# Half-block steps, half-width units, paired norms, a longer ring, x loaded late, and four first loads on ScalarE's queue, in a two-layer decoder trunk on eight cores

**Profiler page.** How to read it: one execution, slowest core, us unless ns; L and a number is a source line. 1 busy time by engine, 2 the same in 40 slices (tenths; PEclk the granted TensorE clock), 3 DMA queues, 4 the chain that set the end, 5 groups by cost and what they waited for, 6 DMA issues and landing times.

```text
span 416.0 us, 6798 instructions; the slowest of 8 cores (410.2 to 416.0 us)
## 1 busy us (share of the span) xinstructions
PE 394.7 (95%) x2874; PEld 255.2 (61%) x2874; DVE 161.5 (39%) x377; ACT 112.8 (27%) x159; POOL 76.1 (18%) x89
## 2 busy tenths in 40 slices
PE   5999999999989989999999999999999799999955
PEld 5898799999679968746534444543366463334311
DVE  1785599931896799223120101000124933100000
ACT  3691941513721543444302010000011030011000
POOL 1004026530074557200000000000005910000000
PEclk9799999999989999999999999999999969999999
DMA  7999998142683142999999999999999999999992
GB/s 149 321 286 341 327 342 308 45 161 102 210 291 106 25 177 102 290 323 329 340 345 342 344 346 329 321 347 347 340 338 338 345 341 314 344 348 344 346 356 97
DMA packets 20094, 115.96 MB, mean 279 GB/s; under 512 B 2592, under 2 KB 3584, under 8 KB 8416
## 3 DMA queue, kind: packets, MB, share of 16 engines
q1 hardware_dynamic: 19776, 115.13, 82.2%
q10 hardware_dynamic: 288, 0.39, 0.5%
HBM read 115.25 MB, written 0.26 MB: 278 GB/s over the span
## 4 chain that ended last, share of the span: by engine, by line
PE 76%; DMA 12%; DVE 6%; POOL 2%; ACT 2%; issue 1%; SPq 0%; DVEq 0%; ACTq 0%; POOLq 0%
PE ps L1012 18%; PE ps L833 10%; PE ps L1224 10%; PE ps L834 10%; PE ps L835 10%; PE ps L1019 9%; DMA xg_raw<-w_all 8%; PE ps L849 4%; DVE w_lo L1357 3%; DMA kn<-amask_d 2%; POOL taps_pool L613 2%; DMA ring<-w_all 2%; PE ps L962 1%; ACT w_hi L634 1%; PE ps L949 1%; DVE c_acc L1534 1%
## 5 line engine op out<-in xcount | busy, mean ns | idle before, releaser
L833 PE MATMUL ps<-w_hi,xg 128*128 128x512 f32 (+1 forms) x204 | 84.1, 412 | 3.3 <-DVE w_lo L1357 3.3
L834 PE MATMUL ps<-w_hi,xg 128*128 128x512 f32 (+1 forms) x204 | 81.5, 399 | 0.0
L835 PE MATMUL ps<-w_lo,xg 128*128 128x512 f32 (+1 forms) x204 | 81.3, 399 | 0.0
L833 PEld LDWEIGHTS ps<-w_hi,xg 128*128 128x128 f32 (+1 forms) x204 | 52.1, 255 | 8.9 <-issue 4.2
L834 PEld LDWEIGHTS ps<-w_hi,xg 128*128 128x128 f32 (+1 forms) x204 | 52.2, 256 | 4.7
L835 PEld LDWEIGHTS ps<-w_lo,xg 128*128 128x128 f32 (+1 forms) x204 | 52.0, 255 | 5.1
L1357 DVE TENSOR_TENSOR w_lo<-ring,w_hi 128x2048 fp32r<-128x2048 f32 x19 | 43.2, 2286 | 24.6 <-ACT w_hi L634 24.5
L613 POOL TENSOR_TENSOR taps_pool<-cT,vecs 128x992 f32<-128x992 f32 x5 | 13.5, 2733 | 146.1 <-ACT cT L788 145.7
L634 ACT ACTIVATE w_hi<-ring 128x2048 fp32r<-128x2048 f32 x19 | 36.2, 1910 | 10.1 <-PE ps L835 10.1
L583 POOL TENSOR_TENSOR kn<-kn,qkg 128x128 f32<-128x128 f32 (+1 forms) x13 | 21.6, 1664 | 54.8 <-DVE kn L1373 54.8
L1501 DVE SCALAR_TENSOR_TENSOR h<-ps,rstd,sil 128x256 f32<-128x256 f32 (+4 forms) x10 | 4.7, 512 | 56.3 <-PE ps L1012 49.8
(11 more groups left out here) (231 smaller groups left out, 540.3 us busy)
## 6 DMA issues: line engine op xcount, KB each, us to landing
ring<-w_all SPq DMA_DIRECT2D x42, 1024.0 KB, 15.8
w_raw<-w_all SPq DMA_DIRECT2D x23, 1024.0 KB, 25.7
xg_raw<-w_all SPq DMA_DIRECT2D x16, 1024.0 KB, 27.3
extra<-w_all SPq DMA_DIRECT2D x7, 1024.0 KB, 28.3
ring<-w_all SPq DMA_DIRECT2D x9, 768.0 KB, 28.5
xT<-xT_d SPq DMA_DIRECT2D x8, 256.0 KB, 8.7
ring<-w_all SPq DMA_DIRECT2D x8, 256.0 KB, 8.8
ht_raw<-w_all SPq DMA_DIRECT2D x2, 1024.0 KB, 31.9
```

Source lines behind the costliest of these rows:

```text
L833: pe.matmul(o, x_hi, hi, start=first, stop=False)
L834: pe.matmul(o, x_lo, hi, start=False, stop=False)
L835: return pe.matmul(o, x_hi, lo, start=False, stop=last)
```

**Old kernel.**

| what | value |
|---|---|
| time, median of 3 runs | 421.55 us (419.33 to 422.07) |
| profiled execution, its own time | 417.76 us |
| its span (first to last instruction, slowest core, 2) | 416.0 us |
| spans of the eight cores | 410.2 to 416.0 us |
| TensorE busy | 394.7 us (95%) |
| VectorE, ScalarE, GpSimd busy | 161.5, 112.8, 76.1 us |
| moved by DMA | 115.96 MB, 279 GB/s over the span |

**Computes.**

```python
# layer 0
h = rms_norm(x, ab_norm_g)
proj = h @ ab_w_in                       # 1024 x 5632: u, gv, and q, k, v of three groups
a = gelu(proj[..., :1024]); u, v = a[..., :512], a[..., 512:]
a_out = chunked_spatial_gating(u, layer_norm(v, ...), sgu_w, sgu_bias)
q, k = rope(rms_norm(q, q_g[g])), rope(rms_norm(k, k_g[g]))    # per head of 64
b_out = merged dilated attention over three (window, rate) groups, 8 heads
x = x + concat([a_out, b_out]) @ ab_w_out
x = x + swiglu(rms_norm(x), w_gate0, w_up0, w_down0)
# layer 1
x = x + mixer_cd(rms_norm(x, cd_norm_g), ...)  # conv of 31 taps with LayerNorm, short gated conv
x = x + swiglu(rms_norm(x), w_gate1, w_up1, w_down1)
```

**Change tried.**

- **Half blocks.** TensorE now takes all tiles of a block through the first half of the rows, then all through the second (STEPS). The block order is v1, gv, u, k1, v0, q1, q2, q0, k2, k0, v2, so that the three q tiles follow one another.
- **Units.** The split buffer holds four units of 1024 columns (half chunks) in place of three chunks. A unit can be split once the unit four before it is used up. `units_at` says at which step the four units of the next block are split.
- **Norms by pairs.** NORM_AT and TURN_AT place the norms and transposes by hand; two tiles share one chain of `rsqrt` on 16 columns, so 7 chains serve 13 tiles.
- **Banks.** Later tiles rotate over five PSUM banks (0, 1, 2, 3, 7).
- **Ring.** The memory saved (16 KB a partition in w_parts, 16 KB in w_raw) and other overlays make a ring of 11 slots; gate_raw takes the place of p_raw and, unlike it, is reused during the projections. w_raw now has four slots. After the projections there are 24 slots.
- **x late.** x_own and x_halo are loaded near the end of the projections; x3 is now x_own itself.
- **First pieces.** The four weight pieces of chunk 0 are issued by ScalarE as its first instructions, ahead of its table load; SyncE no longer issues them.
- **Scores.** Those of heads 0 and 1 are computed ahead of the last half tile; the attention mask is issued when the third last k tile is copied.

```diff
-BLOCKS = [("v", 1), ("gv", 0), ("u", 0), ("k", 1), ("v", 2), ("q", 1), ("q", 2), ("k", 2), ("q", 0), ("k", 0), ("v", 0)]
+BLOCKS = [("v", 1), ("gv", 0), ("u", 0), ("k", 1), ("v", 0), ("q", 1), ("q", 2), ("q", 0), ("k", 2), ("k", 0), ("v", 2)]
...
+STEPS = [(t, half) for b in range(1, len(BLOCKS)) for half in range(2) for t, x in enumerate(TILES) if x[0] == b]
...
+NORM_AT = [K1, K1, K1 + 2, K1 + 2, Q0 - 1, Q0 - 1, Q0, K2, K2, K2 + 2, K2 + 2, K0, K0]
+TURN_AT = [K1 + 4, K1 + 5, K1 + 6, K1 + 7, Q0 + 3, Q0 + 4, Q0 + 6, K2 + 4, K2 + 5, K2 + 7, K2 + 8, K0 + 4, K0 + 5]
...
-RING = 8
+RING = 11
 EXTRA = 7
-SPLITS = 3
+FROM_ACT = 4
+UNITS, UNIT = 4, CHUNK // 2
...
-            w_hi = alloc(split, "w_hi", [P, SPLITS, CHUNK], F32R)
-            w_lo = alloc(split, "w_lo", [P, SPLITS, CHUNK], F32R)
-        w_raw = alloc(ctx, "w_raw", [P, 2, SPLITS, CHUNK])
+            w_parts = alloc(split, "w_parts", [P, UNITS, 2, UNIT], F32R)
+        w_raw = alloc(ctx, "w_raw", [P, UNITS, CHUNK])
...
+            for k in range(FROM_ACT):
+                act.dma_start(raw(0)[:, k * W:(k + 1) * W],
...
+            def split_hi(u):
+                act.wait_ge(*raw_ready(u // 2))
+                act.wait_ge(*unit_free(u))
+                act.activation(part_of(0, u), raw_unit(u), ACT.Copy).then_inc(hi_ready, 1)
...
+            for s, (t, half) in enumerate(STEPS):
+                project_half(t, half)
+                for x in turned_at(s):
                     turn_kq(x)
...
+                if s == len(STEPS) - 2:
+                    pe.wait_ge(tr_used, len(KQ_TILES))
+                    scores(0)
+                    scores(1)
...
             for c in range(4, N_CHUNKS):
                 chunk(c)
+                if raw_slot(c) == S_RAW + 1 and before_in_slot(c) is None:
+
+                    sp.wait_ge(kq_scaled, len(KQ_TILES))
+                    for e in range(2):
+                        load(x_own[OWN * e:OWN * e + OWN], xres_d[HALO:Q, W * e:W * e + W], xres_loaded)
```

More of the change, by code:

```diff
@@ L70, with step_of, last_step @@
 T_U = T_GV[-1] + 1
-T_MIX = T_U + 5
-T_A = T_MIX + 2
-def first_of_block(t):
-    return TILES[t][3] == 0
+STEPS = [(t, half) for b in range(1, len(BLOCKS)) for half in range(2) for t, x in enumerate(TILES) if x[0] == b]
+def step_of(kind, g, a, half):
+    return STEPS.index((next(t for t, x in enumerate(TILES) if x[1:] == (kind, g, a)), half))
+def last_step(b, half):
+    return max(s for s, (t, h) in enumerate(STEPS) if TILES[t][0] == b and h == half)
+K1, K2, K0, Q0 = (step_of(*x, 1) for x in (("k", 1, 1), ("k", 2, 1), ("k", 0, 1), ("q", 0, 0)))
+NORM_AT = [K1, K1, K1 + 2, K1 + 2, Q0 - 1, Q0 - 1, Q0, K2, K2, K2 + 2, K2 + 2, K0, K0]
+TURN_AT = [K1 + 4, K1 + 5, K1 + 6, K1 + 7, Q0 + 3, Q0 + 4, Q0 + 6, K2 + 4, K2 + 5, K2 + 7, K2 + 8, K0 + 4, K0 + 5]
+MIX_AT = last_step(3, 1)
+A_AT = MIX_AT + 3
 def last_of_block(t):
@@ L186 @@
 FULL = {}
-for _t in range(len(TILES)):
-    if last_of_block(_t):
-        FULL[2 * TILES[_t][0] + 1] = ("proj_done", _t + 1)
+for _c in range(C_OUT):
+    FULL[_c] = unit_used(2 * _c + 1)
 for _j in range(len(F0_BLOCKS)):
@@ L235, in build @@
         ident = alloc(ctx, "ident", [P, P])
-        x_own = alloc(ctx, "x_own", [P, W])
-        x_halo = alloc(ctx, "x_halo", [P, D // 4])
         quad = alloc(ctx, "quad", [P, P])
@@ L322, in build @@
-            y_out = alloc(late, "y_out", [P, W])
+            with ExitStack() as out_row:
+                y_out = alloc(out_row, "y_out", [P, W])
+            cT = alloc(late, "cT", [P, 4, Q])
+            yT = alloc(late, "yT", [P, 4, Q])
+            c_acc = alloc(late, "c_acc", [P, 4, OWN])
+            with ExitStack() as turned1:
+                h1T = alloc(turned1, "h1T", [P, NF // 2, P])
+            with ExitStack() as conv:
+                taps_dve = alloc(conv, "taps_dve", [P, OWN, C_TAPS])
@@ L424, in free_after, with turned_at, normed_at, units_at @@
             return act_evac, ACT_TILES.index(t) + 1
-        def turned_at(t):
-            return [x for x in KQ_TILES if min(x + 3, len(TILES) - 1) == t]
-        TR_A = sum(t <= T_A - 3 for t in KQ_TILES)
+        def turned_at(s):
+            return [t for i, t in enumerate(KQ_TILES) if TURN_AT[i] == s]
+        def normed_at(s):
+            return [t for i, t in enumerate(KQ_TILES) if NORM_AT[i] == s]
+        def units_at(s):
+            t, half = STEPS[s]
+            b = TILES[t][0]
+            if s != last_step(b, half) or b + 1 == len(BLOCKS):
+                return []
+            return [4 * (b + 1) + 2 * half, 4 * (b + 1) + 2 * half + 1]
+        TR_A = sum(s <= A_AT for s in TURN_AT)
         def tr_kq(t):
@@ L886, in project_first @@
                 tiles = tiles_of(kind, g)
-                hi, lo = parts(0, 0, W)
+                hi, lo = parts(0, 0)
                 pe.wait_ge(xh_ready, 1)
@@ L1399, in _ @@
                     v.tensor_tensor(sq_sum[:], sq_sum[:], sq[:, k % 2, :], ALU.add).then_inc(sq_added, 1)
-            split_lo(FIRST)
-            split_lo(FIRST + 1)
+            for u in range(4, 7):
+                split_lo(u)
             v.wait_ge(stat_ready, 1)
```

362 lines of the change are left out of this document (172 added, 190 removed).

**Outcome.** The edit saved 2.8% of the run time.

The changed kernel takes 409.17 us, the median of the runs, against 421.50 us for the kernel before on the same chip: a ratio of 0.9715, with a 95% interval of 0.966 to 0.977.

A forecast was written before the change was run, and what follows sets the result against it. The DMA was taken to set the end, beside a busy TensorE. Core 2: 416.0 - 5.9 - 3.6 - 1.5 - 1.3 + 0.6 = 404.3; plus 1 and 1.76, 407.1, or -10.7 against 417.76; from the median 421.55, 411, range 405 to 417.

The forecast's parts named there:

- The end, -5.9: Second feed-forward's last chunks: the larger ring lands weights earlier, ending 5.9 us of waiting; bounds 0 to -5.9.
- The ledger: Count of weights left behind the issue at 218.14: 58 MiB at 3.10 us each, so the last land at 398.
- the slack of 5.7 us: At the end: last weights land at 398, TensorE without waits would want them at 403.7.
- Rival 1: The end stays bound by weights: 416 with half the lead gone (chance 0.18), 421 with all gone (0.05).
- That a microsecond saved in the projections comes back at the end: Kernel before: the DMA sets the end, so time saved in the projections alone returns as waiting for weights there.
- rival 1's worst case: All the lead at the end is lost and the projections' gain swallowed: 421, no change; chance 0.05.
- The two waits for low parts and the fall of the clock, -3.6 and -1.5: Projections: TensorE's two waits for VectorE go, -3.6 us, and the clock's fall behind the first, -1.5 us.
- rival 2: Projections: the three q tiles in a row starve, GpSimd's rotations included; 425 at chance 0.06, 413 to 416 at 0.13.
- The first pieces on ScalarE's queue, -1.3: Start: ScalarE issues the first weight pieces about 0.9 us earlier; gain 1.3 us, between 0 and 3.4.
- Scores ahead, +0.6: Projections' end: a 0.22 us wait goes, but TensorE waits for one evacuation, 0.69 us; +0.6, bounds 0 to +1.
- The slowest of eight, +1: Whole span: gains differ from core to core, so 1 us is added to core 2's sum, giving 405.3.
- the cases inside the range: Outcomes within 405 to 417, with the main case of 409 to 413 at 0.48; some 0.15 left out.

The follow-up runs named there:

- e6: Changed kernel with three of its eleven ring slots never used: 414.3 us, 0.9916 of the kernel before.
- e12: Changed kernel with six of its eleven ring slots opened only at the projections' end: 422.8 us, 1.0008 of the kernel before.
- e3: Changed kernel with three of its eleven ring slots opened only behind the projections: 408.4 us, 0.9721 of the kernel before.
- e4: Kernel before with 36 warm-up products in place of 21: 418.6 us, 0.9983 of the kernel before.
- e5: Kernel before with only its first four weight pieces moved to ScalarE's queue: 418.4 us, 0.9999 of the kernel before.
- e8: Changed kernel with the first two heads' scores behind the last half tile, not ahead of it: 407.4 us, 0.9743 of the kernel before.
- e7: Changed kernel with the norms of k and q done one by one instead of by pairs: 409.1 us, 0.9787 of the kernel before.
- e1: Changed kernel with the first four weight pieces back on SyncE's queue: 407.6 us, 0.9708 of the kernel before.
- e11: Changed kernel with first pieces on SyncE's queue, scores behind the last half tile and 32 warm-up products: 408.7 us, 0.9669 of the kernel before.
- e2: Changed kernel with 36 warm-up products in place of 21: 409.0 us, 0.9726 of the kernel before.

**Why the prediction was right, and where not.**

The forecast was 411 us in 405 to 417, faster; 409.2 was measured. By its steps, on core 2, where the sum gave 404.3 and the span is 404.0:

- **The end, -5.9: right for this core, with a wrong account of the slack.** 5.95 us here, 5.4 as a mean over the cores, and no wait is left. The cause was right in kind (more bytes landed before the rate becomes the limit: e6 and e12 bring the waits back, e3 does not). The ledger had the last weights land at 398, and they did at 398.8 on core 2. But TensorE wants them at 399.0 now and not at 403.7, as it is 4.7 us ahead. The prediction said that the slack of 5.7 us holds also when both start earlier; by e6 it is 2.4, and 1.2% less rate in the third session uses most of that up. Rival 1 therefore lay closer than its 0.23 sounds. The prediction counted "12 unsplit chunks in place of 8" at the end of the projections; e3, with nine there, is as good, as the pauses behind them (share 0.75 from 165 to 180) fill the rest.
- **That a microsecond saved in the projections comes back at the end, in the kernel before: wrong, as far as the traces show.** e4 and e5 don't test it, since what they changed at the start had shrunk to half or to nothing by 54 us. e6 does, beside e5: the first turn came 3.3 us sooner, both kernels waited for weights at the end, and the span was 3.1 shorter. The transfers move with the projections, as their slots come free by what TensorE and VectorE do; the prediction took the date of the last transfer for fixed. The sum did not use this step, since it added all terms, but rival 1's worst case did (421, all gains swallowed): e6 waits for weights nearly as long as the kernel before and still has 2.6 us less of mean span in the same session.
- **The two waits for low parts and the fall of the clock, -3.6 and -1.5: right.** Both waits are gone on all eight cores, and the clock is 1.00 from 70 to 165 us. On core 2 the stretch from the row sums to the first turn shrank by 4.7 - 0.7 = 4.0 us, where the forecast was 3.6 + 1.5 - 0.6 = 4.5 and, with the scores' price as e8 has it, 3.6 + 1.5 - 1.15 = 3.95. The fall behind the first wait stood only on cores 1, 2, 4 and 5, so as a mean it is worth half. Which of the half blocks, the units and the new order ended the two waits, no run tells apart; the pairs were not needed for it (e7). The prices of the new operations: the low part 1282 ns as a mean and 1226 in the median (forecast 1220), the high part 1058 (1050). The pairs save VectorE 10.1 us of small steps (e7; forecast 11). Its twenty low parts grew from 45.8 us (43.2, and 2.6 for the one from p_raw) to 50.5, more than the forecast 3. The fear of rival 2 has not come: GpSimd's first step has a median of 466 ns in place of 2372, and TensorE waits 0.3 us for it once. The Trainium skill ("SBUF — State Buffer", Who interferes with whom) has GpSimd and VectorE share a port pair under a lock; the trace agrees as far as the worst case goes, 4582 ns beside two low parts of 2.3 us, 1482 ns beside the halves.
- **The first pieces on ScalarE's queue, -1.3, bounds 0 to -3.4: the step that failed most.** It has the other sign, and it lies outside its bounds: +2.2 us at the first product and +1.4 in the mean span (after against e1; 1.5 and 1.3 inside e1's session). The step took ScalarE's earlier issue as a gain and the shared engines as its only price. It left out that x, not the weights, would then be waited for: seven pieces were in flight by 2.2 us, and the first of x, which had landed at 4.5 where SyncE issued alone, landed at 10.0. The Trainium skill ("DMA: Bandwidth & Descriptors", Issuing engines are not separate DMA queues) says that a second issuing engine saves only sequencer time; the 0.9 us at most that I drew from it was closer than 1.3, though of the wrong sign too. What it says of the shared engines the runs show, the nine pieces of e1 being issued no later than here. On core 2 the first product did come 0.36 us sooner, which hides the miss in a comparison of that core alone.
- **Scores ahead, +0.6, bounds 0 to +1: right in sign, too small.** The wait is 0.78 us, the exchange costs 1.15 by e8, just outside the bounds.
- **The slowest of eight, +1: too small.** The slowest is 3.2 us above core 2. In the changed kernel little behind the start absorbs a late start, so its spread (8.6 to 11.5 us) stands in the spans (402.6 to 407.2): core 4, the first to start, is the shortest, core 5, the last, the longest. Against that stands the luck of the final store, -1.3 on core 2, that no step had.

So the sum, -11.7, meets core 2's -12.0 with other parts: -5.95, -4.0, -0.7 at this core's start and -1.3 of luck in the store. That it meets it at all is luck too: core 2 was the slowest before and gained most, and the mean of the eight cores fell by 7.9. The time itself hides two errors of opposite sign. The profiled executions differ by 417.76 - 409.08 = 8.7 us where 10.7 was forecast, 2.0 too much; and the forecast started from the median of 421.55, 3.8 above the profiled execution, while after the two agree. So 409.2 came out 1.8 us under 411. The chances of the cases inside the range add to 0.89, not to the 0.85 that was said.

**What to carry to other kernels.**

When TensorE consumes faster than weights arrive, the end is set by how many bytes have landed when the DMA becomes the bound. Keep that as a number (MB by a fixed time): here it orders after, e3, e6, before and e12 by their waits for weights (0.0, 0.0, 4.2, 4.7 and 10.2 us). But count it also from the event that frees the slots, and not only from the start: where slots come free by what the compute engines do, a saving ahead of that event can move the transfers too and be kept, even in a kernel that waits for weights at its end (e6 beside e5). Follow a saving through the trace before it is called absorbed at the end; in e4 it was gone by 54 us, in e11 by 36. And a second issuing queue is worth nothing when what it brings is not what is waited for last; look at which operand would be late next.

**What had not been expected of the hardware.**

- Two engines issued nine pieces of 256 KB no sooner than one did (by 6.97 and 7.05 us, core 5). SyncE's first two issues of x and ScalarE's first three took 0.40 to 0.45 us each, the next one on each queue 2.46 and 2.44; in e1 the first five took 0.41 to 0.43. From issue to landing the pieces took 9.4 us in the median, of x and of weights alike, and 6.7 and 6.8 with SyncE alone.
- GpSimd's first step of a rotation took 0.45 to 0.47 us where VectorE had no low part under way. In the kernel before seven of thirteen started beside a low part of 2.3 us, and six of them took 2.37 to 2.38 us, the seventh 4.58, beside two in a row. In the changed kernel three did, beside halves, and took 1.33 to 1.48 us. So the median fell from 2372 to 466 ns by the new order as well as by the shorter instructions.
- The rate of the weights' transfers differs between the chips by about 1.2% (337 to 340 and 333 to 336 GB/s), and near a balance of transfer and compute that turned a kernel without waits for weights into one with them, on two of its eight cores.
- With 36 warm-up products (e2 and e4) the granted clock between 8 and 16 us was 1.00 on the eight cores whose first product came by 9.4 us, and lower on six of the eight that came later. It was only put off on most: six of the first eight had a fall to 0.50 for 3.4 us or more that began at 33 to 37 us, at or just behind the row sums (products 128x1).
